# Moving the prompt's dilated attention into the sample group's loop, and a last stage that makes y with tokens on the partitions

**Profiler page.** How to read it: one execution, slowest core, us unless ns; L and a number is a source line. 1 busy time by engine, 2 the same in 40 slices (tenths; PEclk the granted TensorE clock), 3 DMA queues, 4 the chain that set the end, 5 groups by cost and what they waited for, 6 DMA issues and landing times. The chain is left out here.

```text
span 2729.1 us, 49798 instructions
## 1 busy us (share of the span) xinstructions
PE 2395.5 (88%) x18820; PEld 2125.8 (78%) x18820; DVE 1268.8 (46%) x2311; ACT 750.3 (27%) x1096; POOL 254.5 (9%) x463
## 2 busy tenths in 40 slices
PE   7699999989999689995669998994999999877597
PEld 3699999989899556664569998993888888666596
DVE  2526599935357133332345435840333443437435
ACT  1333333324133122220123323221332333214321
POOL 0100100000000100000014311003000000012000
PEclk8899999999999889995579999996999999859798
DMA  4999889878499699984378899986646554323594
GB/s 113 330 314 334 294 298 318 298 248 277 151 351 328 222 367 395 404 348 162 102 269 290 318 331 331 331 288 180 216 160 206 175 172 137 136 89 103 190 338 141
DMA packets 259478, 686.05 MB, mean 251 GB/s; under 512 B 33654, under 2 KB 83358, under 8 KB 255628
## 3 DMA queue, kind: packets, MB, share of 16 engines
q1 hardware_dynamic: 210572, 411.02, 43.9%
q0 software_dynamic: 21248, 236.02, 24.4%
q10 hardware_dynamic: 27552, 37.56, 3.9%
HBM read 631.32 MB, written 250.80 MB: 323 GB/s over the span
## 5 line engine op out<-in xcount | busy, mean ns | idle before, releaser
L416 DVE TENSOR_TENSOR w_lo<-w,w_hi 128x2048 fp32r<-128x2048 f32 x180 | 414.7, 2311 | 268.9 <-ACT w_hi L354 256.5
L354 ACT CAST w_hi<-w 128x2048 fp32r<-128x2048 f32 x176 | 335.2, 1908 | 699.1 <-PE zb L320 272.8
L320 PE MATMUL zb<-xh,w_hi 128*128 128x320 f32 x1664 | 493.9, 311 | 23.5 <-ACT w_hi L350 20.6
L320 PE MATMUL zb<-xT_lo,w_hi 128*128 128x320 f32 x1664 | 491.6, 309 | 0.0
L320 PEld LDWEIGHTS zb<-xh,w_hi 128*128 128x128 f32 x1664 | 314.5, 189 | 24.9 <-ACT w_hi L350 20.7
L320 PEld LDWEIGHTS zb<-xT_lo,w_hi 128*128 128x128 f32 x1664 | 314.0, 189 | 0.2
L326 PE MATMUL zb<-xh,w_lo 128*128 128x320 f32 x1664 | 264.9, 311 | 15.4 <-DVE w_lo L416 15.4
L326 PEld LDWEIGHTS zb<-xh,w_lo 128*128 128x128 f32 x1664 | 251.6, 190 | 16.5 <-DVE w_lo L416 16.5
L1882 PE MATMUL hb<-xtc,cmp_w 128*128 128x254 f32 x1024 | 252.4, 383 | 0.7 <-ACT xtc L1813 0.7
L320 PE MATMUL zc<-xh,w_hi 128*128 128x320 f32 x704 | 209.1, 312 | 5.2 <-ACT w_hi L354 3.8
L320 PE MATMUL zc<-xl,w_hi 128*128 128x320 f32 x704 | 208.3, 310 | 0.0
(11 more groups left out here) (376 smaller groups left out, 3468.5 us busy)
## 6 DMA issues: line engine op xcount, KB each, us to landing
out<-in_cache_a_kv POOLq DMA_DIRECT2D x144, 960.0 KB, 6.7
w<-in_w_in_even SPq DMA_DIRECT2D x104, 1024.0 KB, 7.6
ka<-in_cache_a_kv SPq DMA_DIRECT2D x24, 2048.0 KB, 13.8
va<-in_cache_a_kv SPq DMA_DIRECT2D x24, 2048.0 KB, 17.4
w<-in_w_in_odd SPq DMA_DIRECT2D x44, 1024.0 KB, 8.2
sel<-in_cache_c_kv SPq DMA_DIRECT2D x128, 256.0 KB, 5.3
out<-in_cache_a_kv POOLq DMA_DIRECT2D x32, 1008.0 KB, 6.5
raw<-in_cache_c_kv SPq DMA_DIRECT2D x120, 256.0 KB, 3.9
```

The lines of the kernel that those rows point to most:

```text
L320: ins = pe.matmul(self.banks[c][:, 0:T], self.hi[:, q % 2, j, c * P:(c + 1) * P], x[:, q * self.kq + j, :], start=(q == 0 and j == 0 and m ...
L354: act.copy(self.hi[:, q % 2, :, :], self.wt[:, q % 4, :, :]).then_inc(self.hi_ready, 1)
L416: dve.tensor_tensor(self.lo[:, q, :, :], self.wt[:, q, :, :], self.hi[:, q % 2, :, :], ALU.subtract).then_inc(self.lo_ready, 1)
```

**Starting point.**

| | us |
|---|---|
| median of 3 runs | 2724.68 (2713.94 to 2729.09) |
| the profiled execution, its own time | 2730.8 |
| its span in the trace | 2729.1 |
| PE busy in the span | 2395.5 |
| from the first transfer of the sample stage to that of the prompt stage | 313.9 |
| from there to the first transfer of the next stage | 133.6 |
| last stage: until the last product, and after it | 130.8 and 35.3 |

**Computes.**

```python
A_GROUPS = ((128, 1), (512, 4), (2048, 16))          # window, dilation
def block(qb, start):                                # dilated_attention
    for g, (win, dil) in enumerate(A_GROUPS):
        steps = jnp.arange(win // dil + 1) * dil     # keys at these distances
        s = q . k * scale + bias                     # softmax over the steps
        outs.append(softmax(s) @ v); lses.append(m + log(den))
    w = jax.nn.softmax(jnp.stack(lses, axis=-1), axis=-1)
    return einsum('bqhg,gbqhd->bqhd', w, outs)       # = one softmax over the three groups' keys
...
y = rms_norm(x, final_norm)                          # after the odd layer
```

**Change tried.** The prompt stage is gone. Its work stands in the sample group's loop, one head to an iteration, with its own buffers and PSUM banks: `head_scores`, `head_turn` and `head_values` on PE, a longer `softmax` and two more copies on DVE, two exponentials and two copies on ACT. The loads and the store of a head, and the scaling of q, move to POOL and its queue. `turn_o` shares a PSUM bank with the values, so `values` now waits for `o_ready`.

In the last stage PE's loop over groups is written out. While a group is multiplied, ACT scales the x of the group before by `final_norm` only, PE turns it to rows, ACT copies the rows to SBUF, and POOL sums the squares of the first 12 tiles. The division by the root comes last, as one factor per token, spread over ACT, DVE and POOL, and y is stored in six parts.

```diff
-def block_sample_a(nc, k):
+def block_attend_a(nc, k):
...
+                def load_scores(h):
+                    wait(pool, pp_max, h * 2)
+                    settle(pool, k)
+                    for src, dst in ((0, q_p), (QKV, kk_p)):
+                        pool.dma_start(dst[:, :, :], k.zt[src:src + QKV, 0:NP]...).then_inc(pq_in, 16)
+                    for g in range(NG):
+                        pool.dma_start(tab_p[:, g, :], k.toe_a[g]...).then_inc(pq_in, 16)
+
+                def load_values(h):
+                    wait(pool, pp_pv, h)
...
+                def scale_head(h):
+                    pool.wait_ge(pq_in, h * 80 + 80)
+                    settle(pool, k)
+                    pool.tensor_scalar(q_p[:, :, :], q_p[:, :, :], SCALE, None, ALU.mult).then_inc(pp_scaled, 1)
+
+                def store_head(h):
+                    pool.wait_ge(pp_o, h + 1)
...
                 with pool.Fori(1, NB) as b:
                     fill_q(b)
+                    load_scores(b)
+                    scale_head(b)
+                    load_values(b)
+                    store_head(b - 1)
+                store_head(NB - 1)
...
                 def one(b):                                   # ACT
                     evac_k(act, b, 0, evac_a)
                     act.wait_ge(max_done, b + 1)
                     act.activation(s[:, :], s[:, :], ACT.Exp, ...)
+                    for n, (qb, sp_) in enumerate(((1, s1_p), (0, s0_p))):
+                        act.wait_ge(pp_max, b * 2 + (n + 1))
+                        act.activation(sp_[:, :, :], sp_[:, :, :], ACT.Exp, ...).then_inc(pp_exp, 1)
+                    act.wait_ge(pp_turned, b * 2 + 1)
+                    act.copy(pt_p[:, 3:7, :], bank_x[:, :]...).then_inc(pt_act, 1)
+                    act.copy(pt_p[:, 7:9, :], bank_y[:, 0:NP]...).then_inc(pt_act, 1)
...
                 def scores(b, head=True):                     # PE
...
                         quad_score(b, q)
+                        if q == 8 and head:
+                            head_values(b - 1)
...
+                def head_scores(h):
+                    pe.wait_ge(pp_scaled, h + 1)
+                    wait(pe, pp_o, h)
+                    settle(pe, k)
+                    for g in range(NG):
+                        out = bank_x[:, g * NP:(g + 1) * NP] if g < 2 else bank_y[:, 0:NP]
+                        ins = pe.matmul(out, q_p[:, g, P:NP], kk_p[:, g, :], start=True, stop=True)
+                    ins.then_inc(pp_scored, 1)
+                    for g in range(NG):
+                        ins = pe.matmul(bank_z[:, g * P:(g + 1) * P], q_p[:, g, 0:P], kk_p[:, g, 0:P], start=True, stop=True)
+                    ins.then_inc(pp_scored, 1)
+
+                def head_turn(h):
+                    pe.wait_ge(pp_ready, h * 2 + 1)           # 6 transposes of s1_p, then
...
+                    pe.wait_ge(pp_ready, h * 2 + 2)           # 3 transposes of s0_p
...
+                def head_values(h):
+                    pe.wait_ge(pt_act, h * 2 + 2)
+                    pe.wait_ge(pt_dve, h + 1)
+                    pe.wait_ge(pv_in, h * 32 + 32)            # 9 products of 128 x 128
...
-                scores(0)
+                scores(0, head=False)
+                head_scores(0)
                 turn_p(0)
+                head_turn(0)
                 with pe.Fori(1, NB) as b:
                     scores(b)
+                    head_scores(b)
                     values(b - 1)
+                    head_turn(b)
                     turn_p(b)
                     turn_o(b - 1)
                 values(NB - 1)
+                head_values(NB - 1)
                 turn_o(NB - 1)
...
                 with dve.Fori(1, NB) as b:
-                    evac_k(dve, b, 1, evac_d)
+                    evac_k(dve, b, 1, evac_d, lambda: head_out(b - 1))
                     softmax(b)                                # now with the head's, in the same order of steps
                     out_rows(b - 1)
+                    head_weights(b)
                     fill_p(b)
                     out_cols(b - 1)
...
-def block_prompt_a(nc, k):
...
 def block_final(nc, k):
...
+                sp.wait_ge(y_act, 1)
+                sp.dma_start(out_rows[0][:, early], yrow[0:P, 0, early]).then_inc(y_stored, 16)
...
+                def squares(t):                               # POOL, t = 0 to 11
+                    pool.wait_ge(out.z_ready, 4 + t + 1)
...
+                def scaled_x(t):                              # ACT
+                    act.wait_ge(out.z_ready, 4 + t + 1)
...
+                    if t >= OLD:
+                        act.activation(sq[:, t - OLD, :], xT[:, t, :], ACT.Square).then_inc(sq_ready, 1)
...
+                    act.activation(xg[:, t % 8, :], xT[:, t, :], ACT.Copy, scale=gcol[:, t:t + 1]).then_inc(xg_ready, 1)
...
+                def turn(t):                                  # PE
+                    pe.wait_ge(xg_ready, t + 1)
+                    if t % 4 == 0 and t >= 4:
+                        pe.wait_ge(y_kept, 3 * (t // 4))
+                    for j, m in enumerate(sizes):
+                        ins = pe.transpose(ybanks[j][0:m, t % 4 * P:(t % 4 + 1) * P], xg[:, t % 8, j * P:j * P + m], k.ident[:, :])
...
+                def each(it, q):
+                    if it and q in (1, 2):
+                        for t in range(4 * (it - 1) + 2 * (q - 1), 4 * (it - 1) + 2 * q):
+                            turn(t)
+
+                out.pe(pe, lambda e, q: e.wait_ge(mixed.ready, q + 1), each=each)
+                for t in range(OLD, KT):
+                    turn(t)
+                pe.wait_ge(sum_chain, 4)
+                for j, m in enumerate(sizes):
+                    ins = pe.matmul(nbank[0:m, j:j + 1], total[:, j * P:j * P + m], k.ones[:, 0:1], start=True, stop=True)
...
+                dve.wait_ge(turned, KT)
+                dve.wait_ge(y_kept, 9)
+                dve.tensor_scalar(yrow[:, 0, late], ybanks[0][:, :], rs[:, 0:1], None, ALU.mult).then_inc(y_dve, 1)
...
```

More of the change, by code:

```diff
@@ L298, in sync, with pe @@
             self.loop(sp, seg, body, ahead)
-    def pe(self, pe, quarter_wait=None, before=None, inside=None):
+    def pe(self, pe, quarter_wait=None, before=None, inside=None, each=None):
         for q in range(self.nq - 1):
@@ L309, in pe, with group @@
                 before[i](pe)
-            with (contextlib.nullcontext(0) if n == 1 else pe.Fori(0, n)) as it:
+            def group(it):
                 for q in range(self.nq):
@@ L333, in pe @@
                         inside(q)
+                    if each:
+                        each(it, q)
                 if rc is not None:
@@ L341, in pe @@
                         ins.then_inc(self.rows_done, 1)
+            if n == 1 or each:
+                for it in range(n):
+                    group(it)
+            else:
+                with pe.Fori(0, n) as it:
+                    group(it)
     def make_hi(self, act, it, g0, q):
@@ L976, in quad_score, with scores @@
                     ins.then_inc(score_tiles, 1)
-                def scores(b):
+                def scores(b, head=True):
                     quad_turn(b, 0)
@@ new lines, in head_turn @@
+                def head_turn(h):
+                    pe.wait_ge(pp_ready, h * 2 + 1)
+                    settle(pe, k)
+                    for g in range(NG):
+                        for half in range(2):
+                            out = bank_x[:, (2 * g + half) * P:(2 * g + half + 1) * P] if g < 2 else bank_y[:, half * P:(half + 1) * P]
+                            ins = pe.transpose(out, s1_p[:, g, half * P:(half + 1) * P], k.ident[:, :])
+                    ins.then_inc(pp_turned, 1)
+                    pe.wait_ge(pp_ready, h * 2 + 2)
+                    settle(pe, k)
+                    for g in range(NG):
+                        ins = pe.transpose(bank_z[:, g * P:(g + 1) * P], s0_p[:, g, :], k.ident[:, :])
+                    ins.then_inc(pp_turned, 1)
@@ new lines, in _ @@
+                out.make_hi(act, 0, 0, 0)
+                out.act(act, each=each)
+                for t in range(OLD, KT):
+                    scaled_x(t)
+                act.wait_ge(added, 1)
+                act.activation(root[:, 0:2], nbank[:, 0:2], ACT.Sqrt, bias=k.eps[:, :], scale=1.0 / D).then_inc(rooted, 1)
+                act.activation(root[0:NS, 2:3], nbank[0:NS, 2:3], ACT.Sqrt, bias=k.eps[0:NS, :], scale=1.0 / D).then_inc(rooted, 1)
+                act.wait_ge(rs_ready, 1)
+                act.wait_ge(y_kept, 9)
@@ L1597, in _ @@
+                ins.then_inc(added, 1)
             @block.vector
```

289 lines of the change are left out of this document (141 added, 148 removed).

**Predicted.** The prediction saw idle PE in the prompt stage and the tail, and a loop full on PE and DMA, PE setting its period. -133.6 + 48 - 13.5 = -99 us gave 2626 us, range 2605 to 2655.

**After the run.** The kernel now needs 3.8% less time.

The changed kernel takes 2616.74 us (median of 4 runs, 2611.00 to 2621.72) against 2724.79 us (4 runs, 2713.94 to 2729.09): a ratio of 0.9616, 95% interval 0.9588 to 0.9644. The forecast was 2626, range 2605 to 2655, faster.

A forecast was written before the change was run, and what follows sets the result against it.

The forecast's parts named there:

- The bound: Prompt stage: steps wait for each other and nothing is saturated; removing it gives -133.6 us. Sample loop: PE and DMA full.
- PE's period: Sample loop with one head per iteration: PE's period grows by 5.7 us, from 32.9 to 38.6; bounds 5.2 and 7.5.
- DMA's period: Sample loop: 39.3 us with a head at 5.2, between 38.3 and 40.0; 0.7 above PE's, hidden because loads run ahead.
- lead of about 15: Sample loop: about 15 us by which loads run ahead, subtracted from DMA's excess over 7 periods to price a DMA-bound loop.
- the first rival: Sample loop: DMA becomes the bound, a head costing more than 5.9 us; +10 us at 8, +36 at 11.8; chance 0.19.
- DVE and ACT: Sample loop: the head's softmax chain is covered with 2.2 us to spare before `head_turn`, and costs nothing.
- the second rival: Sample loop: the softmax chain is not covered, perhaps 1.5 us an iteration, +12 us, 2638; chance 0.13.
- POOL: Sample loop: a head's loads, scaling and store on POOL have more than 20 us in hand and cost nothing.
- Start and end of the loop: Sample loop: start +2, first sequence +3.4 and +2.05, six periods 34.2, end +6.3; together +48 us (40 to 68).
- Its three terms: Loop's end: `head_scores(7)` delays the last V's release, +2.0 us; `head_values(7)` +3 (2 to 4); store by POOL +1.3.
- The last stage: Last stage: transposes within the product +5.3 us (5 to 8), tail gains 18.8 (15 to 21); net -13.5 (-18 to -7).
- Sum: Whole kernel: -133.6 + 48 - 13.5 = -99 us, giving 2631.8 for the profiled execution and 2626 as the prediction.

The follow-up runs named there:

- the moved order: Changed kernel with the head's 9 transposes behind the sample's own 5 instead of ahead, on PE and DVE: 2614.27 us, a single execution.
- the doubling: Changed kernel with every transfer of a head issued a second time, into buffers nobody reads: 2654.26 us, ratio 0.9762.
- the two runs: Changed kernel with each head's transfers issued twice (2654.26 us, ratio 0.9762), and with 2 of 9 value products per head (2611.41 us, ratio 0.9595).

**Why the prediction was right, point by point.**

**The bound.** Right: the prompt stage was idle time, and the loop could take a head at the price of PE's work. -133.6 stands.

**PE's period.** +5.7 predicted, +4.45 measured (37.35 against 32.90), below the lower bound of 5.2. By the timeline `head_scores` is 2.02 (2.72 from the sample's last scores to the values, 0.70 before; 2.0 predicted) and `head_values` 2.11 (2.05). The term that was mis-sized is `head_turn` with the four waits: 1.3 + 0.3 predicted, 0.40 measured (1.59 from the first transpose behind the values to the next scores, 1.19 before). Transposes in a row start 0.11 to 0.125 apart, not the 0.146 that I took from a quad, whose last one is followed by a hand-over. Nine of them are 1.04, and the sample's own five take 0.55 where they took 1.19. The moved order brings 0.27 of these 0.64 back, the gap ahead of `turn_o` and the step behind it. Most of the rest stands in PE's timeline of before, at the end of the loop's body:

```profile
1092.80 0.30 PE L1024 MATMUL tps<-ident,orow 128*128 128x128 f32 x1
1093.33 1.09 PE L964 MATMUL kps<-ident,ka 128*128 128x128 f32 x8 [0.23 <-issue]
```

From `turn_o` to the next scores are 0.53 us here, 0.23 of it idle with no wait that the profile shows; it is 0.11 in the changed kernel, and with the moved order 0.24 behind `turn_o` and no gap at the body's end. Why this step went away in both is open; the prediction had not looked for it.

**DMA's period.** 39.3 predicted; 39.0 by bytes (15.43 MB at 396 GB/s). A head costs 11.2% of 349 us / 8 = 4.9 of packets' time; 5.2 was taken. The steps held, and the doubling shows how they end: beyond the lead transfers are the bound. The lead of about 15 that the first rival went by had no row under it; the two runs give 12 to 17 and 12 to 14, so it was near by luck. The first rival is excluded for this kernel (no wait for `ka` or `va` in mid-loop), but it stands closer than my 0.7 us a period says: PE turned out faster than forecast, so the difference is 1.6.

Of the 358 GB/s that the Trainium skill, "DMA: Bandwidth & Descriptors", section Specifications, gives for one core's HBM traffic, as half of a stack's 716: the loop of this one core moves 396 with heads and 389 to 393 with doubled heads. The page's figure would have made DMA's period 43.1 us, an estimate; by the measured rate it is 39.0.

**DVE and ACT.** 2.2 us to spare predicted, 2.4 measured; the second rival is excluded.

**POOL.** Tables land after 8.9 us at the median, with q scaled at 1119.3 and wanted at 1137.8. Right.

**Start and end of the loop.** Start and first period grew by 8.2 us (80.7 to 88.9), where 2 + 3.4 + 2.05 = 7.45 was predicted. The first head's transfers were 3.6 of it, not 2; the upper bound of 4 had them whole. They act mostly in the second sequence's K: with its pieces sent sooner, start and first period fall by 4.5. Six periods gave 3.2 + 5 x 4.45 = 25.4 instead of 34.2. The end took 2.1 more, not 6.3. Its three terms can be read off the two timelines, in us behind softmax 7. `head_scores(7)` does delay the release of the last V by 2.0 (2.53 against 0.51), but PE's last wait for it ends at 24.1, and at 24.5 before: the transfers took the delay up. `head_values(7)` takes 2.75 (3 predicted), part of it time in which PE had waited for a copy ahead of `turn_o`, so `turn_o` comes only 1.2 later. From there to the next stage 5.9 pass instead of 5.0, +0.9 for +1.3. Sum +35.7 instead of +48, under the lower bound of 40. This is the smallest growth that the traces allow: with all traces of the same attention it is 36 to 43, 39 between the means. So the forecast was some 9 to 12 too large, while the lower bound is hardly missed.

**The last stage.** -14.0 against -13.5. The transposes within the product: +4.4 for +5.3. The chain that ended last has six groups of six of them, 0.66 us each, so 4.0 for 36: again 0.110 apart and not 0.146. The whole stretch varies more than that, 133.7 to 137.8 us in eleven traces of the changed stage, 130 to 131 in two of the old. The tail: 16.9 for 16.5, but by errors of opposite sign. The first store goes out 6.1 us after the last product (7.2 predicted), and 2.6 MB take 8.5 us where I had 6.5 at the loop's rate; 1.5 more pass behind the last byte. The stores of before, 2.64 MB, also took some 8 us. Cut into thirds, the stores move at 373, 413 and 188 GB/s before, 396, 241 and 296 in the changed kernel, 382, 403 and 195 without POOL's scaling, 384, 413 and 252 with the last one on SP's queue: one third is slow each time, and why is open.

**Sum.** 2631.8 predicted for the profiled execution, 2615.5 measured. Of the 16.3, 12.3 are the loop's growth, 0.5 the last stage, 3.4 stages that the diff does not touch, and the rest rounding. The forecast was right in its mechanism, and no rival came true; one term, the growth of the attention stage, was about a quarter too large, and the range had room for it.

**What to carry to other kernels.**

Work of a stage that idles can be put into a loop in which both PE and DMA look full, if each engine's period is summed by itself: the longer one decides only after its lead is used up, so count the iterations. A lead can be measured by doubling transfers that nobody reads. Price a run of like instructions by the distance of their starts within the run, not by a group that ends in a hand-over; and before removing a slow row from a tail, look what else ends last, here the stores and what follows their last byte. And before a difference of a few us between two traces is explained, see how far two traces of the same code lie apart: a period repeated to 0.1 us here, a stage only to 4.

**What the runs showed of the hardware.**

- DVE's scaling of 128 x 1536 f32 in SBUF took 4.38 us beside POOL's 64 x 1536, and 1.01 without. POOL's ran from 2601.55 to 2605.71, DVE's from 2602.14 to 2606.52, so it ended 0.8 after POOL's. This agrees with the Trainium skill, "SBUF — State Buffer", section "SBUF: two separate sides": of a VectorE operation in a two-port mode and a GpSimd operation, the first to start has the shared ports for the whole instruction. ACT's scaling of 1536 columns in the same time took 1.57 us.
- A table load on ACT takes 1.28 us, and one before the root covers squares and copies too: with the root early none follows.
- When PE waits for transfers by turns, the granted clock falls: 0.87 in a stretch in which it is busy for 30.2 of 40 us, 1.00 in one with 39.1.
- A store of 0.39 MB among 2.62 MB at the program's end, moved from POOL's queue to SP's, made the tail 1.5 us shorter (19.3 and 19.2 to 17.7), nearly all of it behind the last byte.
